# Up projection of a gated MLP: blocks of 408, 416 and 512 tokens in place of 344, weights split by halves, products ordered by term

## What was changed

The first part covers tokens 8 to 2063 in 5 blocks of 416, 416, 408, 408 and 408; the second part covers tokens 16 to 2063 in 4 blocks of 512. A tile is then 9 groups of 24 matmuls in place of 12. Each half of a weight tile (one for each part) is loaded and split by itself. Within a group all 8 high x high products come first, then high x low, then low x high, and each term waits only for its own pieces. Ahead of the first tile the order of the splits is block 0, half 0, block 1, half 1, and the other blocks. Nine groups go round the eight banks, so the bank's user before is found by a search: at the first two groups of every second tile it is two groups back.

```diff
-        GROUPS = 2 * N_BLOCKS
         LAST = M_FF // 2 - 1
+
+        A_FIRST = N_META - 8
+        A_AT = [0, 416, 832, 1240, 1648, 2056]
+        A_BLOCKS, B_BLOCKS = len(A_AT) - 1, 4
+        B_COLS = SEQ // B_BLOCKS
+        GROUPS = A_BLOCKS + B_BLOCKS
+        a_cols = lambda n: slice(A_FIRST + A_AT[n], A_FIRST + A_AT[n + 1])
+        a_width = lambda n: A_AT[n + 1] - A_AT[n]
+        b_cols = lambda n: slice(N_META + n * B_COLS, N_META + (n + 1) * B_COLS)
...
-        block_cols = lambda n: slice(n * N_TOK, (n + 1) * N_TOK)
-
-        def bank(u, part, n):
-            return (u * GROUPS + part * N_BLOCKS + n) % 8
+        def bank(u, group):
+            return (u * GROUPS + group) % 8
+
+        def bank_user_before(u, group):
+
+            back = 1
+            while True:
+                tiles_back, other = (0, group - back) if back <= group else (1, group - back + GROUPS)
+                if bank(u ^ tiles_back, other) == bank(u, group):
+                    return tiles_back, other
+                back += 1
...
             def load(m):
-                sp.wait_ge(split_lo, m + 1)
-                sp.dma_start(weight[:], w_tiles[bass.ds(m, 1)].rearrange("o p a k c -> p (o a k) c")).then_inc(weight_loaded, 16)
+                for part in range(2):
+                    sp.wait_ge(split_lo, 2 * m + part + 1)
+                    sp.dma_start(weight[:, part], w_tiles[bass.ds(m, 1), :, part].rearrange("o p k c -> p (o k) c")).then_inc(weight_loaded[part], 16)
...
             def tile(m, i, u):
-                pe.wait_ge(split_hi, m + 1)
-                pe.wait_ge(split_lo, m + 2)
-                for part in range(2):
-                    for n in range(N_BLOCKS):
-
-                        before = part * N_BLOCKS + n - 8
-                        if before >= N_BLOCKS:
-                            pe.wait_ge(b_used, m * N_BLOCKS + before - N_BLOCKS + 1 + N_BLOCKS)
-                        elif before >= 0:
-                            pe.wait_ge(a_evacuated, m * N_BLOCKS + before + 1 + N_BLOCKS)
-                        elif before + GROUPS >= N_BLOCKS:
-                            pe.wait_ge(b_used, m * N_BLOCKS + before + N_BLOCKS + 1)
-                        else:
-                            pe.wait_ge(a_evacuated, m * N_BLOCKS + before + GROUPS + 1)
-                        pe.wait_ge(x_split_lo, n + 1)
-                        for k in range(KD):
-                            for w, y in ((w_hi, x_hi), (w_hi, x_lo), (w_lo, x_hi)):
-                                mm = nc.tensor.matmul(psum[:, bank(u, part, n), 0:N_TOK], w[:, u, part, k, :],
-                                                      y[:, k, block_cols(n)],
-                                                      start=(k == 0 and w is w_hi and y is x_hi), stop=(k == KD - 1 and w is w_lo))
-                        mm.then_inc(products_done, 1)
+                for group in range(GROUPS):
+                    part, n = (0, group) if group < A_BLOCKS else (1, group - A_BLOCKS)
+                    cols, width = (a_cols(n), a_width(n)) if part == 0 else (b_cols(n), B_COLS)
+                    tiles_back, other = bank_user_before(u, group)
+                    if other < A_BLOCKS:
+                        pe.wait_ge(a_evacuated, m * A_BLOCKS + (1 - tiles_back) * A_BLOCKS + other + 1)
+                    else:
+                        pe.wait_ge(b_used, m * B_BLOCKS + (1 - tiles_back) * B_BLOCKS + other - A_BLOCKS + 1)
+                    pe.wait_ge(split_hi, 2 * m + part + 1)
+                    pe.wait_ge(x_split_hi, n + 1 if part == 0 else A_BLOCKS)
+                    out = psum[:, bank(u, group), 0:width]
+                    for k in range(KD):
+                        nc.tensor.matmul(out, w_hi[:, u, part, k, :], x_hi[:, k, cols], start=(k == 0), stop=False)
+                    pe.wait_ge(x_split_lo, n + 1 if part == 0 else A_BLOCKS)
+                    for k in range(KD):
+                        nc.tensor.matmul(out, w_hi[:, u, part, k, :], x_lo[:, k, cols], start=False, stop=False)
+                    pe.wait_ge(split_lo, 2 * m + part + 3)
+                    for k in range(KD):
+                        mm = nc.tensor.matmul(out, w_lo[:, u, part, k, :], x_hi[:, k, cols], start=False, stop=(k == KD - 1))
+                    mm.then_inc(products_done, 1)
             tile_loop(pe, tile)
...
+            def split(m, i, u, part):
                 if isinstance(i, int) and i > LAST:
                     return
-                act.wait_ge(weight_loaded, 16 * m + 16)
+                act.wait_ge(weight_loaded[part], 16 * m + 16)
                 act.wait_ge(products_done, (m + 1) * GROUPS)
-                nc.scalar.activation(w_hi[:, u], weight[:], ACT.Copy).then_inc(split_hi, 1)
+                nc.scalar.activation(w_hi[:, u, part], weight[:, part], ACT.Copy).then_inc(split_hi, 1)
 
             def split_x(n):
-                nc.scalar.activation(x_hi[:, :, block_cols(n)], x[:, :, block_cols(n)], ACT.Copy).then_inc(x_split_hi, 1)
-            for n in range(N_BLOCKS):
-                if n == N_BLOCKS // 2:
-                    split(0, 0, 0)
+                nc.scalar.activation(x_hi[:, :, a_cols(n)], x[:, :, a_cols(n)], ACT.Copy).then_inc(x_split_hi, 1)
+            for n in range(A_BLOCKS):
                 split_x(n)
+                if n < 2:
+                    split(0, 0, 0, n)
...
-                for n in range(N_BLOCKS):
-                    skip = N_META if n == 0 else 0
-                    cols = hidden[:, u, n * N_TOK - N_META + skip:(n + 1) * N_TOK - N_META]
-                    dve.wait_ge(products_done, (m + SLOTS) * GROUPS + N_BLOCKS + n + 1)
-                    nc.vector.tensor_tensor(cols, cols, psum[:, bank(u, 1, n), skip:N_TOK], ALU.mult).then_inc(b_used, 1)
+                for n in range(B_BLOCKS):
+                    cols = hidden[:, u, n * B_COLS:(n + 1) * B_COLS]
+                    dve.wait_ge(products_done, (m + SLOTS) * GROUPS + A_BLOCKS + n + 1)
+                    nc.vector.tensor_tensor(cols, cols, psum[:, bank(u, A_BLOCKS + n), 0:B_COLS], ALU.mult).then_inc(b_used, 1)
             tile_loop(dve, tile)
```

More of the change, by code:

```diff
@@ L2249, in ffn_up @@
     weight_loaded, split_hi, split_lo, products_done, a_evacuated, conv_done, gelu_done, b_used, tap_done, stored = sems(name, [
-        "weight_loaded", "split_hi", "split_lo", "products_done", "a_evacuated", "conv_done", "gelu_done", "b_used", "tap_done", ("stored", 2)])
+        ("weight_loaded", 2), "split_hi", "split_lo", "products_done", "a_evacuated", "conv_done", "gelu_done", "b_used", "tap_done", ("stored", 2)])
     x_split_hi, x_split_lo = sems(name + "_x", ["x_split_hi", "x_split_lo"])
@@ L2277, in load @@
             def load(m):
-                sp.wait_ge(split_lo, m + 1)
-                sp.dma_start(weight[:], w_tiles[bass.ds(m, 1)].rearrange("o p a k c -> p (o a k) c")).then_inc(weight_loaded, 16)
+                for part in range(2):
+                    sp.wait_ge(split_lo, 2 * m + part + 1)
+                    sp.dma_start(weight[:, part], w_tiles[bass.ds(m, 1), :, part].rearrange("o p k c -> p (o k) c")).then_inc(weight_loaded[part], 16)
             def store(m, u):
-                sp.wait_ge(b_used, m * N_BLOCKS + 2 * N_BLOCKS)
+                sp.wait_ge(b_used, m * B_BLOCKS + 2 * B_BLOCKS)
                 sp.dma_start(hidden_out[bass.ds(m, 1)].rearrange("o p t -> p (o t)"), hidden[:, u, :]).then_inc(stored[u], 16)
@@ L2328, in _ @@
         def _(act):
-            act.sem_inc(a_evacuated, N_BLOCKS)
-            def split(m, i, u):
+            act.sem_inc(a_evacuated, A_BLOCKS)
+            def split(m, i, u, part):
                 if isinstance(i, int) and i > LAST:
                     return
-                act.wait_ge(weight_loaded, 16 * m + 16)
+                act.wait_ge(weight_loaded[part], 16 * m + 16)
                 act.wait_ge(products_done, (m + 1) * GROUPS)
-                nc.scalar.activation(w_hi[:, u], weight[:], ACT.Copy).then_inc(split_hi, 1)
+                nc.scalar.activation(w_hi[:, u, part], weight[:, part], ACT.Copy).then_inc(split_hi, 1)
             def split_x(n):
-                nc.scalar.activation(x_hi[:, :, block_cols(n)], x[:, :, block_cols(n)], ACT.Copy).then_inc(x_split_hi, 1)
-            for n in range(N_BLOCKS):
-                if n == N_BLOCKS // 2:
-                    split(0, 0, 0)
+                nc.scalar.activation(x_hi[:, :, a_cols(n)], x[:, :, a_cols(n)], ACT.Copy).then_inc(x_split_hi, 1)
+            for n in range(A_BLOCKS):
                 split_x(n)
+                if n < 2:
+                    split(0, 0, 0, n)
             def tile(m, i, u):
-                split(m + 1, i + u, 1 - u)
+                for part in range(2):
+                    split(m + 1, i + u, 1 - u, part)
                 act.wait_ge(conv_done, m + 1)
-                for n in range(N_BLOCKS):
+                for n in range(A_BLOCKS):
```

(21 more changed lines are left out.)

## What the kernel has to compute

```python
hn = _rms_norm(h, norm_ffn_pre[l])                       # [16 + 2048, 1024]
up = hn @ ffn_w_up[l]                                    # 2 x 2816 columns
a = _causal_dwconv(up[..., :D_FF], ffn_conv_w[l], ffn_conv_b[l])   # 3 taps over tokens
f = (jax.nn.gelu(a, approximate=True) * up[..., D_FF:]) @ ffn_w_down[l]
h = h + _rms_norm(f, norm_ffn_post[l])
return h[:, N_META:, :]
```

## The kernel as it stood

| | us |
|---|---|
| median of 3 runs | 3611.79 |
| the profiled execution | 3610.6 |
| its span | 3608.7 |
| PE busy | 3337.1 (92%) |
| DVE busy | 1444.4 (40%) |
| ACT busy | 995.4 (28%) |
| mean granted TensorE clock | 0.959 |

### Its profile

One profiled execution on the slowest core, in us unless ns is written; L12 is line 12 of the kernel. 1 busy time (PEld: TensorE's weight loads), 2 busy tenths in 40 slices (PEclk: granted clock), 3 DMA queues, 4 the chain that ended last, 5 costly groups with the idle time before them and its releaser, 6 DMA issues. The chain is left out here.

```text
span 3608.7 us, 70473 instructions
## 1 busy us (share of the span) xinstructions
PE 3337.1 (92%) x28510; PEld 3107.1 (86%) x28510; DVE 1444.4 (40%) x2550; ACT 995.4 (28%) x1542; POOL 121.4 (3%) x126
## 2 busy tenths in 40 slices
PE   6999999999775888869989979999999999899998
PEld 6999999999654777759978879999999999788887
DVE  6566652222384566654444442222222222311433
ACT  5211123433472444441123331111111111211311
POOL 0000000000001222210000000000000000000000
PEclk7999999999776999979999989999999999999999
DMA  5333343343473333333334311111111110411332
GB/s 149 94 116 117 114 142 126 120 127 120 175 260 106 90 92 93 84 129 128 105 129 139 115 65 47 46 46 46 46 46 46 46 46 24 147 50 49 126 120 96
DMA packets 297472, 357.70 MB, mean 99 GB/s; under 512 B 133248, under 2 KB 245760, under 8 KB 285872
## 3 DMA queue, kind: packets, MB, share of 16 engines
q1 hardware_dynamic: 297392, 356.59, 31.0%
HBM read 221.52 MB, written 135.00 MB: 99 GB/s over the span
## 5 line engine op out<-in xcount | busy, mean ns | idle before, releaser
L2321 PE MATMUL psum<-h_hi,up_w_hi 128*128 128x344 f32 x2112 | 675.6, 320 | 15.3 <-DVE up_w_lo L2365 15.3
L2321 PE MATMUL psum<-h_lo,up_w_hi 128*128 128x344 f32 x2112 | 676.5, 320 | 0.0
L2321 PE MATMUL psum<-h_hi,up_w_lo 128*128 128x344 f32 x2112 | 674.4, 319 | 0.0
L434 PE MATMUL psum<-x_hi,proj_w_hi 128*128 128x344 f32 x1632 | 534.5, 327 | 8.4 <-DVE proj_w_lo L521 7.9
L434 PE MATMUL psum<-x_lo,proj_w_hi 128*128 128x344 f32 x1632 | 524.6, 321 | 0.0
L434 PE MATMUL psum<-x_hi,proj_w_lo 128*128 128x344 f32 x1632 | 523.5, 321 | 0.0
L2321 PEld LDWEIGHTS psum<-h_hi,up_w_hi 128*128 128x128 f32 x2112 | 397.5, 188 | 15.4 <-issue 15.4
L2321 PEld LDWEIGHTS psum<-h_hi,up_w_lo 128*128 128x128 f32 x2112 | 397.6, 188 | 0.0
L2321 PEld LDWEIGHTS psum<-h_lo,up_w_hi 128*128 128x128 f32 x2112 | 397.1, 188 | 0.0
L434 PEld LDWEIGHTS psum<-x_hi,proj_w_hi 128*128 128x128 f32 x1632 | 309.1, 189 | 10.1 <-issue 8.0
L434 PEld LDWEIGHTS psum<-x_lo,proj_w_hi 128*128 128x128 f32 x1632 | 308.9, 189 | 1.4
(11 more groups left out here) (310 smaller groups left out, 5144.1 us busy)
## 6 DMA issues: line engine op xcount, KB each, us to landing
up_weight<-in_w_up_tiles SPq DMA_DIRECT2D x22, 1024.0 KB, 4.9
scratch_hidden<-up_hidden SPq DMA_DIRECT2D x22, 1024.0 KB, 3.9
down_a_raw<-scratch_hidden SPq DMA_DIRECT2D x32, 704.0 KB, 5.6
proj_area<-scratch_s_tab SPq DMA_DIRECT2D x32, 608.5 KB, 3.8
scratch_s_tab<-proj_area SPq DMA_DIRECT2D x16, 1089.0 KB, 4.3
proj_weight<-in_w_in_tiles SPq DMA_DIRECT2D x34, 512.0 KB, 4.1
scratch_gates<-proj_mixed SPq DMA_DIRECT2D x16, 1032.0 KB, 4.0
chunk_pre<-scratch_roles SPq DMA_DIRECT2D x128, 128.0 KB, 2.7
```

The source lines that it names most:

```text
L434: mm = nc.tensor.matmul(psum[:, bank(v, n), 0:N_TOK], w[:, v, k, :], x[:, k, cols], start=(k == 0 and w is w_hi and x is x_hi), stop=(k == ...
L2321: mm = nc.tensor.matmul(psum[:, bank(u, part, n), 0:N_TOK], w[:, u, part, k, :], y[:, k, block_cols(n)], start=(k == 0 and w is w_hi and y ...
```

## Expected

TensorE, the only full engine, was taken to bound the up projection by its products plus the time before the first. 3611.8 - 29.7 (tiles) - 8.5 (start) + 0.2 (last multiplication, stage change) = 3573.8; predicted 3574 us, range 3565 to 3586.

## On the chip

Change in run time: -0.44%.

The changed kernel takes 3594.85 us (median of 5 runs, 3590.01 to 3598.89) against 3611.79 for the kernel before (5 runs, 3607.14 to 3618.01): a ratio of 0.9956, with a 95% interval of 0.9945 to 0.9968. That is 12 to 20 us less, where 3574 us, 38 less, was forecast, with a range up to 3586.

A forecast was written before the change was run, and what follows sets the result against it.

The forecast's parts named there:

- The start: Ahead of the up projection's first tile: first product near 2097.5 against 2105.75, first part done 9 us sooner, 8.5 net.
- the 1.2 GHz level: TensorE at the up projection's start: lower clock for some 3 us after the first product, as in the kernel before.
- What would cost nothing: Up projection, every second tile's first groups: waits for VectorE's last multiplications cost nothing, as TensorE has another group to do.
- one way to a slower kernel: Up projection: 2 x 198 waits inside groups drain TensorE's queue 0.2 us each, 79 us, about 3653 us; chance slower 0.02.
- The product's price: Up projection tiles: 183.0 and 186.2 ns for 408 and 416 columns, 225.7 for 512; 1.35 us less a tile, 29.7 in all.
- the forecast's line: Straight line from up projection's 156.7 ns at 344 columns to down projection's 225.7 at 512; each product carries a fixed part.
- Counting the products in a window of 100 us: Source of both prices: 638 up projection products give 156.7 ns each, 443 down projection products 225.7 ns each.

## Afterwards

### Why the prediction was wrong in its size

**What makes the kernel faster.** The forecast was 3574 us, 38 less than before; measured were 3594.85. The measured gain, 16.9 us by the medians (11.6 to 19.9 by the interval), is two things in the traces. The first product of the up projection comes 5.1 us after the first split of the activations instead of 13.9, and the first part of the first tile is done 8.07 us sooner. And 22 tiles take 44.79 us each instead of 45.31, 11.4 us. Two things make a tile shorter, and a straight line through the measured 157.3 ns at 344 columns and 231.7 at 512, both with activation rows of 2064 columns, sizes them (estimate): 0.44 ns a column and 5 ns a product. A tile streams 24 columns fewer than before (5 blocks make 2056 and 4 make 2048, where 12 of 344 made 4128) 24 times, 0.25 us; and 216 products carry the fixed part in place of 288, 0.36 us. The sum of 0.61 is near the measured 0.52, and some two fifths of it are columns left out and not fewer products. From the first split to the down projection's first product the stage is 1007.20 us in place of 1026.54. The spans of the two profiled executions differ by less than these 19.3 us, by 11.6: the code ahead of the stage, which is the same, took 6.8 us longer, and the code behind it 1.0.

**The start: right in its mechanism, 0.9 us short.** The forecast was a first product 5.6 us after the first split and 9 us off the first tile's first part; measured 5.1 and 8.07. The forecast let TensorE run at the 1.2 GHz level for as long as before, some 3 us. But the mean granted clock from the first product to the end of the first part was 0.91, against 0.94 before, which costs 0.8 us more (estimate). With all waits put ahead of the group, the first product came 2.7 us later, so 2.7 of its 8.76 us come from waiting for each term's pieces only. The rest is put down to half a weight behind the first block, which was not changed by itself.

**What would cost nothing: right.** The forecast named one way to a slower kernel: that a bank's user before can be only two groups back, and that two waits stand inside each group. The trace shows no idle time of TensorE in the stage after 6.6 us at its start, and with the waits moved ahead a tile stayed at 44.79 us.

**The product's price: wrong, and this is the miss.** The forecast took 225.7 ns for 512 columns from the down projection, drew a straight line from there to the up projection's 344-column products (156.7), and read 183.0 and 186.2 ns for 408 and 416 off it: 1.35 us less a tile, 29.7 us in all. The changed kernel shows 231.6 ns, 185.2 to 186.4 and 190.4 to 191.5, a tile gains 0.52 and all of them 11.4. The missing 0.83 us a tile, 18 us over 22 tiles, is laid open by two changes to the kernel, which read other tokens' activations and keep the number and width of the products:

- With the second part's blocks read from multiples of 2048 bytes, rows 2048 columns apart, and waits and order as they were, 512 columns took 226.7 ns and a tile 44.37 us: 0.42 us a tile, half of the miss.
- With the first part's blocks placed so too (last two tiles only), 416 columns took 186.7 ns and 408 columns 185.0: about 0.3 us a tile more (0.27 by these products themselves, 0.05 by the 512-column group behind them, which then no longer follows a block at the old place).

So the main cause of the miss, some 0.74 of the 0.83 us, is where a block's rows lie in the activations. The remaining 0.09 is about what the 408-column products cost over the line even at the new places: 185.0 ns, where a line through the measured 157.3 and 226.7 gives 183.7 (72 products a tile).

The step that failed was to carry the down projection's price to another operand layout. One end of the forecast's line, 344 columns, had activation rows of 2064 columns; the other, 512 columns, came from the down projection, where the weights are the moving operand, at multiples of 2048 bytes. The line came out too flat, so its fixed part, 15 ns a product, was three times the 5 ns that one layout shows.

The order of the products is a smaller matter. Slice by slice again, with the blocks at their own places, a tile took 44.68 us, 0.11 less, all of it in the 408- and 416-column blocks. The forecast assumed without a word that the order does not matter. Whether the 0.11 would come on top of the new places was not tried.

**A smaller slip, which cancelled.** Counting the products in a window of 100 us counts those that cross its edges too: 638 for what VectorE's first taps, 18 tiles apart, show to be 635.6 (288 products in 45.31 us, 157.3 ns), and 443 for 441 (226.7 ns). Both levels were some 0.4% low, and their difference stayed.

**A rule that does not carry over.** The Trainium skill, page "TensorE: Matmul & The Clock Gate", section "Back-to-back issue gap", gives 518 cycles for 512 columns as the isolated gap, and about 131 ns as the sustained one. No product of 512 columns here came near 131 ns. At a granted clock of 1.00, which is the 2.4 GHz level, the traces have 544 cycles (226.7 ns) where every row of the moving operand begins at a multiple of 2048 bytes of its tensor and every weight slice at a multiple of 512, and 556 (231.6 ns) for rows of 2064 columns; the measurement decides.

**What stays open.** Why the address matters is not settled. With start column, row pitch and operands varied from group to group, thirteen kinds of 512-column groups gave 227 to 233 ns. Weights read from the activations' rows, with a moving operand at the cheap place, were as dear as the dear moving ones (232 ns), so both operands' addresses take part. Which starts and distances are cheap was not measured beyond these, nor where the tensors lie in absolute terms. Part of a block's price comes from the block ahead of it: the first 512-column group of a tile averaged 228.6 ns behind a block at the old place, and the next ones 226.7. A kernel that keeps the right tokens in rows of 2048 columns wasn't tried; the run with other tokens shows the price and not that such a layout fits.

### What to carry to other kernels

A matmul's fixed part is not one number. Before widening blocks on the strength of another stage's pace, compare start address and row pitch of both operands; with rows of 2064 columns every 512-column product here cost 5 ns more than with rows of 2048 from columns 0, 512, 1024 and 1536, 9 of the 18 us that were missing. Take both ends of a line from one layout, and count the columns too, not only the products. Where a stage is bound by products, read its pace from a period that the program repeats (a tile), not from a count in a window, and compare stages from their own first instruction, since the code ahead of this one drifted by 20 us between executions. Halving the first weight and waiting for pieces term by term gave 8 us together here, once, at the start of the stage.

### What the runs showed of the hardware

- Time of a 512-column product between fp32r operands, granted clock 1.00 (2.4 GHz): 226.7 ns with every row of the moving operand at a multiple of 2048 bytes and the weight slices at multiples of 512, 229.6 with rows of 2048 columns from column 16, 231.6 with rows of 2064 columns, 233 with one row read again and again from column 16.
- With activation rows of 2064 columns the time went up by 0.44 ns a column from 118.1 ns at 256 columns over 157.3 at 344 to 231.7 at 512.
- The same width, 344 columns, cost 155.9 to 162.2 ns by block with the products ordered by term. The Trainium skill, page "SBUF — State Buffer", section "Operand start alignment", asks of an operand only that it start at a multiple of its element size, 4 bytes for fp32; every start here meets this, so it is a rule on what is allowed, and the price differs among allowed starts.
- Two products in a row with the same weights were no cheaper: slice by slice a tile took 44.68 us with such pairs and without. The order by term cost 0.11 us a tile with the new blocks and 0.23 with 344 columns, and why is not shown.
- A wait on a semaphore that is long fulfilled, between two products, showed no cost: 44.79 us a tile with two of them inside each group or none.
